# Mixer output kept as a 2-byte view of the first head set, values freed by the heads alone, first second norm's squares on two engines

### Which function is being tuned?

```python
u = rmsnorm(h, norm_mix_g)
q, f, i, og, xp, ga, gb = split(u @ w_in)
o = hgrn2_mixer(q, f, i, lb)             # S_t = diag(f_t) S_{t-1} + (1-f_t) i_t^T ; o_t = S_t^T q_t, per head
o = rmsnorm(o, hg_norm_g)                # per head
ya = (o * sigmoid(og)) @ w_br_hgrn
yb = pool_mixer(xp, w_pool_grp, pool_scale) @ w_br_pool    # trailing means over 2, 4, 8, 16 tokens
mixed = sigmoid(ga) * ya + sigmoid(gb) * yb
h = h + mixed @ w_out
u = rmsnorm(h, norm_ffn_g)
h = h + (silu(u @ w_ffn_gate) * (u @ w_ffn_up)) @ w_ffn_down
return rmsnorm(h, final_norm_g)[:, 16:]
```

### What was edited?

MIX becomes a bf16 view of head set 0's f32 block; the heads use the sets one further on (head 0 set 1, head 1 set 2, head 2 set 0). V of tile t then waits for the heads of tile t-1 and no longer for its output projection; head 0 waits for the whole merge, and head 2 for the output projection's residuals. Pooling of later tiles waits for head 7, not 5. The second norm is spawned at priority 0 (was 1), and in tile 0 its squares alternate between ScalarE and VectorE. One weight unit, WXP0, is loaded ahead of x, in place of WF0 and WI00.

```diff
-PRE = 2
+PRE = 1
+class Half:
+    def ap(self, a=0, b=None, p=128):
+        return self.buf.ap((self.a + a) // 2, (self.a + b) // 2, p).bitcast(BF16)
...
-        MIX = [VB.sub(j * NTM, NTM) for j in range(8)]
+        MIX = [Half(HS[0]["blk"], j * NTM, NTM) for j in range(8)]
...
-            for u in (UIDX["WF0"], UIDX["WI00"], UIDX["WI01"], UIDX["WI02"], UIDX["WI03"])[:PRE]:
+            for u in range(UIDX["WXP0"], UIDX["WXP0"] + PRE):
...   norm
+                locked = mode != "split" or gates is not None
-                    k = kc % (4 if mode == "split" else 2)
-                    if mode != "split":
+                    k = kc % (2 if locked else 4)
+                    if locked:
                         yield Lock("SQF")
...   s_v
             if t:
-                yield Count(("res", t - 1), 8)
+                yield Count(("head", t - 1), 8)
...   s_pool1
-                yield Gate(("proj", t, PG), ("hs", t, 5))
+                yield Gate(("proj", t, PG), ("hs", t, 7))
...   s_head
-            s = HS[h % HSN]
+            s = HS[(h + 1) % HSN]
             if h == 0: ... if t:
+                    yield Count(("mix", t - 1), 8)
-            if h == 2:
-                yield Count(("mix", t - 1) if t else ("pooled", 0), 8 if t else 4)
+            if h == 1 and t == 0:
+                yield Count(("pooled", 0), 4)
+            if h == 2 and t:
+                yield Count(("res", t - 1), 8)
...   s_merge
-            yield Spawn(1, s_norm2(t))
+            yield Spawn(0, s_norm2(t))
...   s_norm2
-            yield from norm(t, ..., "sum" if t >= POOL_FROM - 1 else "mm", ...)
+            yield from norm(t, ..., "split" if t == 0 else "sum" if t >= POOL_FROM - 1 else "mm", ...)
```

More of the change, by code:

```diff
@@ L166, in sub, with __init__, rg @@
         return Buf(self.t, self.key, self.off + a, n)
+class Half:
+    def __init__(self, buf, a, n):
+        self.buf, self.a, self.n = buf, a, n
+    def ap(self, a=0, b=None, p=128):
+        b = self.n if b is None else b
+        assert a % 2 == 0 and b % 2 == 0 and self.a % 2 == 0
+        return self.buf.ap((self.a + a) // 2, (self.a + b) // 2, p).bitcast(BF16)
+    def rg(self, a=0, b=None):
+        b = self.n if b is None else b
+        return self.buf.rg((self.a + a) // 2, (self.a + b + 1) // 2)
 class Arena:
@@ L616, in norm @@
                           flags=[(out_flag, t, kc, c0)] if out_flag else [])
-            if mode == "split" and t == 0:
+            if mode == "split" and t == 0 and not gates:
                 consts()
@@ L865, in s_norm2 @@
                 yield Count(("u2", t - 1), 8)
-            yield from norm(t, H[t % NH], P_G2, U2, RSTD[1], "sum" if t >= POOL_FROM - 1 else "mm", gates=[Gate(("res", t, j)) for j in range(8)],
+            yield from norm(t, H[t % NH], P_G2, U2, RSTD[1], "split" if t == 0 else "sum" if t >= POOL_FROM - 1 else "mm", gates=[Gate(("res", t, j)) for j in range(8)],
                             apply_gate=Gate(("u2free", t - 1)) if t else None, out_flag="u2")
```

### What did one profiled run look like?

How to read it: one execution, slowest core, us unless ns; L and a number is a source line. 1 busy time by engine, 2 the same in 40 slices (tenths; PEclk the granted TensorE clock), 3 DMA queues, 4 the chain that set the end, 5 groups by cost and what they waited for, 6 DMA issues and landing times.

```text
span 2195.2 us, 38054 instructions; the slowest of 8 cores (2185.3 to 2195.2 us)
## 1 busy us (share of the span) xinstructions
PE 2097.4 (96%) x11476; PEld 1108.0 (50%) x11476; DVE 1010.5 (46%) x1752; ACT 1040.3 (47%) x1519; POOL 654.5 (30%) x816
## 2 busy tenths in 40 slices
PE   5776999999999999999999999999999999999998
PEld 2432455555455554555445555555555455544447
DVE  3542464447545634552236534734266236523223
ACT  4741774366356724741348527722377259312021
POOL 5342241130231434143322460144224430441200
PEclk9989999999999999999999999999999999999999
DMA  9999899797555584546745675456654844566566
GB/s 183 224 194 230 197 236 263 190 226 228 158 174 151 149 244 137 162 147 179 236 138 152 183 214 151 143 164 199 203 156 141 251 153 151 148 177 197 158 196 201
DMA packets 223093, 405.24 MB, mean 185 GB/s; under 512 B 24208, under 2 KB 64528, under 8 KB 222896
## 3 DMA queue, kind: packets, MB, share of 16 engines
q1 hardware_dynamic: 189200, 328.30, 50.1%
q0 software_dynamic: 32064, 72.63, 16.4%
q10 hardware_dynamic: 1632, 1.88, 0.3%
HBM read 385.94 MB, written 53.08 MB: 200 GB/s over the span
## 4 chain that ended last, share of the span: by engine, by line
PE 85%; DMA 9%; DVE 3%; issue 2%; ACT 1%; POOL 0%; ACTq 0%; DVEq 0%; POOLq 0%
PE psa L480 75%; DMA wr<-wpk 8%; PE psa L644 5%; DVE ba L613 2%; PE psa L762 1%; PE psa L776 1%; DMA fa<-xT 1%; PE psa L795 1%; PE psa L796 1%; PE psa L811 1%; PE psa L603 0%; DVE fa L783 0%; PE psa L585 0%; PE psa L702 0%; DVE ba L886 0%
## 5 line engine op out<-in xcount | busy, mean ns | idle before, releaser
L480 PE MATMUL psa<-ba,wr 128*128 128x456 bf16 (+2 forms) x9536 | 1892.4, 354 | 37.5 <-DMA wr<-wpk 15.1
L480 PEld LDWEIGHTS psa<-ba,wr 128*128 128x128 bf16 x9536 | 923.9, 98 | 908.4 <-issue 66.1
L885 ACT ACTIVATE fa<-psa 128x456 f32<-128x456 f32 (+1 forms) x198 | 108.0, 551 | 291.9 <-PE psa L480 251.6
L753 POOL TENSOR_TENSOR ba<-fa 128x456 bf16<-128x456 f32 (+1 forms) x48 | 57.9, 1207 | 591.8 <-ACT fa L736 260.6
L886 DVE TENSOR_TENSOR ba<-psa,fa 128x456 bf16<-128x456 f32 (+1 forms) x198 | 124.2, 629 | 238.7 <-PE psa L480 212.3
L573 POOL TENSOR_TENSOR fa<-fa 128x456 f32<-128x456 f32 (+1 forms) x160 | 156.9, 988 | 227.7 <-DMA fa<-xT 115.9
L644 PE MATMUL psa<-wr,ba 128*114 128x512 bf16 (+1 forms) x576 | 134.9, 387 | 4.8 <-DMA wr<-wpk 4.8
L745 DVE TENSOR_TENSOR_SCAN fa<-ba,fa 128x456 f32<-128x456 bf16 (+1 forms) x72 | 81.1, 1126 | 118.3 <-ACT fa L743 118.3
L347 POOL DMA_DIRECT2D wr<-wpk x145 | 77.6, 535 | 188.0 <-PE psa L480 95.0
L783 DVE SCALAR_TENSOR_TENSOR fa<-fa,psa 128x128 f32<-128x128 f32 x288 | 98.8, 343 | 74.1 <-PE psa L776 61.2
L832 ACT ACTIVATE fa<-psa 128x456 f32<-128x456 f32 (+1 forms) x72 | 39.7, 552 | 183.8 <-PE psa L480 180.8
(11 more groups left out here) (83 smaller groups left out, 1727.0 us busy)
## 6 DMA issues: line engine op xcount, KB each, us to landing
wr<-wsc SPq DMA_DIRECT2D x1040, 256.0 KB, 2.9
wr<-wpk POOLq DMA_DIRECT2D x128, 256.0 KB, 15.0
wsc<-wr POOLq DMA_DIRECT2D x128, 256.0 KB, 14.4
wr<-wsc SPq DMA_DIRECT2D x72, 192.0 KB, 2.4
fa<-xT SPq DMA_DIRECT2D x6, 1824.0 KB, 12.9
outT<-fa SPq DMA_DIRECT2D x6, 1824.0 KB, 8.3
wr<-wsc SPq DMA_DIRECT2D x72, 128.0 KB, 2.4
fa<-xT SPq DMA_DIRECT2D x2, 1840.0 KB, 11.5
```

Of the source, the lines that this page charges most:

```text
L480: last = e.matmul(ps[bank][:, 0:c1 - c0], lhsT=sl[0].ap(i * 128, (i + 1) * 128), rhs=s_.ap(c0, c1), start=(start and i == 0), stop=(stop a ...
L885: yield act(lambda e: e.activation(out=sg.ap(0, nt), in_=ps[bg][:, 0:nt], func=AF.Silu), [PS(bg)], [sg.rg(0, nt)], tset="S", banks=[bg])
```

### How fast was the old version?

| | us |
|---|---|
| median of 3 runs | 2201.36 (2200.42 to 2242.55) |
| profiled execution | 2196.77 (span of its slowest core 2195.2) |
| PE busy in the span | 2097.4 (96%) |
| ACT / DVE / POOL busy | 1040.3 / 1010.5 / 654.5 |
| chain that ended last | PE 85%, DMA 9%, DVE 3% |

### What was predicted before the run?

The prediction took TensorE to bound the kernel from about 226 us on, with tile 0 before that waiting for weights on saturated DMA engines. It summed 2201 - 10 - 1 to about 2190 us, range 2174 to 2206 us.

### What happened to the run time?

New time over old: 0.9935, so faster.

The changed kernel takes 2185.86 us (median; 2183.94 to 2187.31) against 2200.89 us: a ratio of 0.9935 (95% interval 0.9916 to 0.9955), about 15 us. Ratios are taken over executions in which no die ran slow, here without the 2242.55 us of the kernel before. Between the profiled runs the cores' spans fell by 10.9 us in the mean (2189.8 to 2178.9).

The account below looks back on a forecast made before the run.

Parts of the forecast that it names:

- the values of tile 1 fill half of the waits between tiles 0 and 1: Boundary of tiles 0 and 1: tile 1's values fill half of TensorE's 19.7 us idle time, some 10 us won.
- In later tiles zero, give or take 5 us: Later tiles: moved gates only reorder work that already fills TensorE; zero, give or take 5 us.
- the loads end tile 0 no sooner: Tile 0, 25 to 200 us: DMA engines are saturated, so no other load order ends this part much sooner.
- a shorter chain in its second norm gains 1 or 2 us: Tile 0's second norm: squares on two engines shorten a chain of 8 steps by 1 or 2 us.
- The counter-case: Eight boundaries: values no longer cover the second norm, 3 to 4 us idle each, nothing won in tile 0; about 2230 us.

### Why the prediction's number held and its reasons did not

The number was right: 2190 us forecast, 2185.86 measured, inside 2174 to 2206. But its sum was made of the wrong terms, and that the number held is luck: the time it counted on between the first two tiles was not won, and about as much came from the later tiles, which it had put at zero.

**Main cause.** The change is faster because pooling of tile t now waits for head 7 and not for head 5. That holds the merge of tile t back, and the feed-forward of tile t-1 fills the time. In the order of TensorE's list, before, 360, 240, 120 and then 0 of its 528 products stood ahead of the merges; after, 288 to 418. Without the backlog TensorE's idle time from 500 to 2100 us falls from 17.7 to 0.5 us. This is shown: that one gate moved in the kernel before gives a ratio of 0.9938, against 0.9935 for the whole change; and with pooling's buffers placed so that either gate can be used, the changed kernel takes 2218.34 us with the gate at head 5 and 2183.41 us with it at head 7. Over the eight kernels measured, the fewest products ahead of a merge and the idle time from 500 to 2100 us go together: 0 products with 17.7 and 27.0 us, 96 with 16.4, 160 with 8.1, 288 and more with 0.5 to 1.8.

**That the values of tile 1 fill half of the waits between tiles 0 and 1, some 10 us: failed.** In the mean of the cores the idle time from 175 to 250 us rose from 16.3 to 19.5 us, and the values of tile 1 began at 232.0 us (224.7 before). The prediction named what broke it, the first norm of tile 1, and still counted half of the idle time; it had the norm wait for the last gate product of tile 0, but that was done by 194 us, and what came last were the norm's own sums. It also took all 14.2 us of waits for weights in the kernel before for the output projection's; 4.8 of them were in front of the merge. Timeline of the changed kernel (start, duration, work, idle time before; L493 is the dense product, `psa<-fa,wr` the output projection, L617 a norm's sum, L627 its application):

```profile
193.57 0.55 PE L617 MATMUL psa<-ba 128*128 128x456 bf16 x2
194.75 0.83 PE L617 MATMUL psa<-ba 128*128 128x456 bf16 x2 [0.63 <-ACT ba L615]
195.47 1.70 PE L493 MATMUL psa<-fa,wr 128*128 128x456 bf16 x8
199.40 2.50 PE L493 MATMUL psa<-fa,wr 128*128 128x456 bf16 x8 [2.23 <-DMA wr<-wpk]
...
216.00 1.70 PE L493 MATMUL psa<-fa,wr 128*128 128x456 bf16 x8 [1.01 <-DMA wr<-wpk]
217.54 0.55 PE L617 MATMUL psa<-ba 128*128 128x456 bf16 x2
...
222.05 0.70 DVE L627 SCALAR_TENSOR_TENSOR ba<-fa 128x456 bf16<-128x456 f32 x1 [2.24 <-ACT fa L623]
...
228.86 3.20 PE L493 MATMUL psa<-ba,wr 128*128 128x456 bf16 x8 [1.38 <-DVE ba L627]
```

After the first sums at 193 us the rest of that norm's sums stand in TensorE's list behind the output projection, which waits for its weights until 216 us; the norm is applied from 222 us, and only then can heads and values of tile 1 start. The kernel before had the same order: sums until 192 us, the next at 215.77, behind its last projection product. The Trainium skill, "PSUM — Partial Sum Buffer", section "Engine vs sequencer instructions", says that products start and complete in program order; the trace agrees, with the next sums at 217.54 us, right behind the last projection product at 216.00. An earlier release of the values does not help here, where their input is made behind the same queue; with the values made to wait again the changed kernel took 2188.31 us (ratio 0.9943), and its waits from 500 us on were 1.5 us in the mean.

**In later tiles zero, give or take 5 us: failed.** It was -17.2 us of idle time, and no half clock from 500 to 2100 us where there had been 12.8 us of it. The prediction read "busy all the time" from one stretch, 300 to 400 us, and took the later ones to be nearly like it. The waits were there in the profile: seven of 9.1 us in all before products that need the feed-forward's activations, and one of 5.1 us for a norm. It saw that the moved gates change the order of the work, but gave the new order no price, as TensorE seemed full.

**That the loads end tile 0 no sooner and a shorter chain in its second norm gains 1 or 2 us: too good.** Idle time up to 500 us rose by 11.0 us. 4.1 us are, nearly all, waits for down-projection weights around 380 us: the feed-forward of tile 0 now runs ahead of the merge of tile 1 and catches up with its loads (3.3 us in the kernel before with only pooling's gate moved). 5.7 us lie between 25 and 175 us: in the mean of the cores the waits for weight loads rose there from 4.4 to 7.7 us and those inside the heads from 25.1 to 27.1. One of the latter, the first row below (waits over the whole span), is in front of head 1, which now waits for tile 0's pooling, since both use head set 2:

```profile
PE psa L779 <- DVE ba L770: 2.7, 1, 2.7
...
PE psa L617 <- DVE ba L612: 6.4, 6, 1.5
```

With pooling's buffers in head set 0, so that only head 2 waits for pooling, the waits inside the heads were 25.4 us, as before the change, and those for weights 7.4; which of the edits makes the weights late, the other unit loaded ahead of x for one, was not tried alone. The second row is the sums of norms that wait for squares on VectorE. The second engine brought no shorter chain: on the slowest cores tile 0's second norm has its last sum 11 us after the start of the last projection product (227 and 216 us) where it was 10 (224 and 214), and from 175 to 250 us the norms' sums wait 6.2 us in the mean of the cores (4.7).

**The counter-case, 3 to 4 us of new idle time at each boundary, did not come**: 0.5 us are left in all from 500 us on. But the order is fragile, and the later pooling gate alone does not keep it in the changed kernel: with the second norm at its old priority that took 2218.41 us (ratio 1.0065), with 16.4 us of idle time from 500 to 2100 us.

### What carries over to other kernels?

Where a scheduler fixes the order and one engine is 96% busy, count how much of the low-priority work is done at the same point of each tile: if that falls from tile to tile, a backlog can end in waits as here, and a gate that delays the high-priority work can pay. Read the waits of the repeating part as a whole; seven small ones and one of 5 us were worth more here than the 19.7 us that stood out behind the first loads. And before filling idle time with released work, find where in the same queue that work's own input is made.

### What was not expected of the hardware?

The price of a wait on TensorE can be more than the wait: after 5.12 us of idle time the next eight products took 3.20 us and not 1.71. In the kernel before 12.8 us at the lower clock level lie from 500 to 2100 us, in the changed one none. Not every wait is followed by it: on the core shown it is three stretches, at 853, 1119 and 2048 us, for thirteen waits.
